# Copying the longest caches in 23 large pieces instead of 89 small ones

## The chip, the cores and the metric

The kernel runs as one program on one core of a Trainium2 chip. The metric is the time of one execution on the device in microseconds (us), given as the median of three runs. The profile shows one further execution, taken by the hardware profiler, with the start and the duration of every instruction, the granted clock of TensorE, and the packets of the core's 16 DMA engines.

## The reference

One step of a one-layer decoder, for a prompt of 512 tokens and for 8 samples of one token each:

```python
h = modulate(rms_norm(x, g_pre_mix), shift_m, scale_m)      # shift, scale, gate = silu(c) @ w_ada
u, q, k, v, z_pool, z_att = jnp.split(h @ w_in, IN_SPLITS, axis=-1)
...
k_ext = jnp.concatenate([k_hist, k_g], axis=1)              # samples: cache rows, then the new row
new_kv.append(k_ext[:, -keep:])
new_kv.append(v_ext[:, -keep:])
...
mix = (jax.nn.sigmoid(z_pool) * y_pool + jax.nn.sigmoid(z_att) * y_att) @ w_out
x = x + gate_m * rms_norm(mix, g_post_mix)
h = modulate(rms_norm(x, g_pre_ffn), shift_f, scale_f)
hu_ext = jnp.concatenate([conv_hist, h @ w_up], axis=1)
...
x = x + gate_f * rms_norm(ffn, g_post_ffn)
```

There are three attention groups with caches of 128, 512 and 2048 rows for each of the 8 samples, a row being 512 floats. Every cache is an output too, shifted by one row: rows 1 to the last move down by one, and the new token's row is put at the end. For the group of 2048 rows that is 2047 x 512 floats for each sample, 33.5 MB for the keys and as much for the values. Nothing computes on these copied rows; they only have to be in place at the end.

## The kernel before

All the large products go through one routine. A weight matrix is cut into 150 units of 128 x 1024 floats (512 KB): 60 "pair" units (4 pairs of heads, k = 0 to 14 in each) for `w_in`, then 2, 8 and 4 units for the pooling maps and the two projections, 8 "out" units for `w_out`, 44 "up" units for `w_up` and 24 "down" units for `w_down`. For each unit n:

- SyncE (SP) issues the load of the unit into `raw`, a ring of four buffers (`unit`, L321 to L325). The load waits until the buffer's last unit, n - 4, has been split.
- ScalarE (ACT) makes `w_hi` from `raw` (`split`, L640), and VectorE (DVE) then makes `w_lo` (L879). Both are rings of two, so that the split of unit n waits for TensorE (PE) to end unit n - 2.
- PE does 48 matmuls (L1274) with the two halves, and ACT or DVE moves the result out of `acc`.

Every engine runs a fixed list in the order in which it is written. SP's list holds every DMA of the kernel, so that all share one queue: loads of units, loads of the modulation weights `w_ada` (`ada_load`, L337, 1 MB each), stores, and the shifted copies of the caches (`copy`, L348), which go from HBM to HBM. The copies of the 2048-row group are cut in 89 pieces; a place for a piece stands behind 9 of the 15 units of each pair (k = 1, 3, 4, 6, 7, 9, 10, 12, 13; places 0 to 35), behind each of the 44 up units (places 36 to 79) and behind every second of the first 18 down units (places 80 to 88). At each place SP issues two DMAs, one for keys and one for values, each of 8 samples x 16 stretches x 736 floats (368 KB). The 512-row group has 16 such pieces (4088 bytes a row) and the 128-row group 4; both stand between the pair units too. Nothing but the end of SP's list waits for `copy_done`.

Two spots of these lists come up again below. In the first pair PE takes `w_ada` slot 8 (tile `ada_first`, "ada 0" in `TURN`) between unit 2 and unit 3, and SP issues that load behind unit 4's, so behind places 0, 1 and 2. And behind the out units ACT's list reads so (DVE's has `split` and the sum of squares in the same order):

```python
for m in range(8):
    s = ("out", m)
    done(act, ("out", m, 0))
    split(N["out", m, 0] + 2)
    act.activation(halves(mixT[:, m, :]), of(s), ACT.Copy, scale=0.5)
    if m >= 2:
        act.wait_ge(ssqd, m - 1)
    act.activation(halves(sq[:, m % 2, :]), of(s), ACT.Square, scale=0.5).then_inc(free(s), 1)
root(2)
```

At m = 7 the unit that is split there is the second up unit, and what follows are the last tile's copy and square and the root of the norm on which the whole second half of the layer waits.

Of the kernel before, what the change touches and what calls it, by code (L numbers as in the profile page):

```python
# [85 lines left out]
def program(nc, ins, outs):  # L86
# [5 lines left out]
    with ExitStack() as ctx:  # L92
        def sem(name):
            return ctx.enter_context(nc.semaphore(name))
# [210 lines left out]
        silu_zeroed, copy_done, rows_done = sem("silu_zeroed"), sem("copy_done"), sem("rows_done")  # L305
# [14 lines left out]
        def _(sp):  # L320
# [16 lines left out]
                sp.dma_start(ada_slot(s)[:, :, :], block_of(w_ada, ADA[s] * 2 * P, 2 * P)).then_inc(ada_in[s % 8], 16)  # L337

            def shifted(g, kv):
                j, n = ((4, 1016), (16, 1022), (89, 736))[g]  # L340
                a = caches[g][kv][0].rearrange("b l s d -> b (l s d)")[:, DA:]
                o = outs["new"][g][kv][1][0].rearrange("b l s d -> b (l s d)")[:, 0:(WINS[g] - 1) * DA]
                return tuple(x.rearrange("b (e j n) -> b e j n", e=16, n=n) for x in (o, a)), j

            def copy(g, j):
                for kv in range(2):
                    (o, a), _ = shifted(g, kv)
                    sp.dma_start(o[:, :, j:j + 1, :], a[:, :, j:j + 1, :]).then_inc(copy_done, 16)  # L348
# [47 lines left out]
            def beside(n):  # L396

                p, k = divmod(n, NU)
                if p < PAIRS:
                    if k in (1, 3, 4, 6, 7, 9, 10, 12, 13):  # L400
                        copy(2, p * 9 + (1, 3, 4, 6, 7, 9, 10, 12, 13).index(k))
                    if k in (0, 2, 5, 11):
                        copy(1, p * 4 + (0, 2, 5, 11).index(k))
                    if k == 8:
                        copy(0, p)
                    if k == 11:
                        store_v(p, 0)
                    if k == 12:
                        store_k(p, 0)
                    if k == 13:  # L410
                        store_k(p, 1)
                    if k == 14:
                        store_v(p, 1)
                    if k == (2 if p else 4):
                        ada_load(SADA + NA * p)
                    if k == 7:
                        ada_load(SADA + NA * p + 1)
                    if k == 10:
                        if p == 0:
                            sp.wait_ge(hist_turned, 1)  # L420
                            sp.wait_ge(vec_turned, 1)
                        ada_load(SADA + NA * p + 2)
# [115 lines left out]
            sp.wait_ge(rows_done, 16 * (2 + CONV_TAIL))  # L538
            sp.wait_ge(new_rows, 16 * 2 * NG)
            sp.wait_ge(tail_stored, 32)  # L540
            sp.wait_ge(copy_done, 16 * 2 * (89 + 16 + 4))
            for i in range(2):
                sp.wait_ge(k_out[i], 16 * PAIRS * NG // 2)
            for g in range(NG):
# [1176 lines left out]
```

## Time and profile before

| | before |
|---|---|
| median of 3 runs | 1147.38 us (1146.67 to 1148.69) |
| profiled execution, its own time | 1149.04 us |
| its span, first to last instruction | 1147.2 us |
| PE busy | 1062.7 us (93%) |
| mean granted clock of TensorE | 0.949 |
| DMA, all queues | 216.01 MB, mean 188 GB/s |

The profiled execution is 1.7 us above the median; 1.8 us of its time lie outside the span. A busy PE is not a PE at its peak, since matmuls are pipelined; what counts for a change are the stretches in which PE waits, and for what.

### The profile page before, as it was taken

To read this page: it belongs to the slowest core of one execution; us is meant where nothing else is said; L and a number is where in the kernel's file an instruction comes from. 1 tells how busy PE (TensorE), PEld (TensorE's weight loads), DVE (VectorE), ACT (ScalarE), POOL (GpSimd) and SP (SyncE) were. 2 spreads that over 40 slices of the span, in tenths; PEclk is the share of its full clock that TensorE was granted. 3 is DMA by queue.
4 is the path that set the end of the run, shared out by engine and by line. 5 is a ranking of instruction groups with operands and counts; after the bars stand their busy time and mean duration, and the time that the engine had idled before them with its cause. 6 is when DMAs were issued, how large, how long until landed. Compare 5 with 4: busy or idle time off the path is not lost.

```text
span 1147.2 us, 20596 instructions
## 1 busy us (share of the span) xinstructions
PE 1062.7 (93%) x8653; PEld 994.6 (87%) x8653; DVE 485.5 (42%) x884; ACT 417.5 (36%) x667; POOL 119.6 (10%) x165
## 2 busy tenths in 40 slices
PE   5879999999999999979989697399999999999996
PEld 3769999999999999967957696399999999999994
DVE  5413324322433243253733334755656565522224
ACT  5314422442244234335301233554444444422222
POOL 1000300030004000504501300300000000000000
PEclk8889999999999999979989898599999999999997
DMA  9877777757775775233752327156666666455312
GB/s 321 260 260 258 236 233 236 238 169 241 233 234 181 238 253 186 85 123 131 239 171 68 122 81 247 58 164 220 224 224 223 222 223 223 145 173 166 111 40 74
DMA packets 226856, 216.01 MB, mean 188 GB/s; under 512 B 6173, under 2 KB 191901, under 8 KB 226749
## 3 DMA queue, kind: packets, MB, share of 16 engines
q1 hardware_dynamic: 226765, 214.70, 57.3%
q8 instruction: 69, 1.13, 0.4%
q14 instruction: 22, 0.18, 0.0%
HBM read 207.27 MB, written 96.03 MB: 264 GB/s over the span
## 4 chain that ended last, share of the span: by engine, by line
PE 84%; SPq 5%; DVE 4%; ACT 2%; POOL 2%; issue 1%; DMA 1%; ACTq 0%; POOLq 0%; DVEq 0%
PE acc L1274 72%; SPq L348 2%; PE psT L1566 2%; PE psS L1438 2%; PE psT L1452 2%; SPq L337 1%; PE psS L1318 1%; POOL tha L621 1%; DMA ada_first<-in_w_ada 1%; POOL ssq L581 1%; PE psS L1426 1%; PE psT L1466 1%; SPq L325 1%; PE psS L1424 1%; PE psS L1542 1%
## 5 line engine op out<-in xcount | busy, mean ns | idle before, releaser
L1274 PE MATMUL acc<-act_hi,w_hi 128*128 128x260 f32 x1824 | 380.7, 290 | 22.8 <-DVE act_lo L1123 7.2
L1274 PE MATMUL acc<-act_hi,w_lo 128*128 128x260 f32 x1824 | 372.1, 286 | 0.0
L1274 PE MATMUL acc<-act_lo,w_hi 128*128 128x260 f32 x1824 | 372.0, 286 | 0.0
L879 DVE TENSOR_TENSOR w_lo<-raw,w_hi 128x1024 fp32r<-128x1024 f32 x150 | 191.8, 1279 | 381.7 <-ACT w_hi L640 381.1
L1274 PEld LDWEIGHTS acc<-act_hi,w_hi 128*128 128x128 f32 x1824 | 286.4, 192 | 32.5 <-issue 24.1
L1274 PEld LDWEIGHTS acc<-act_lo,w_hi 128*128 128x128 f32 x1824 | 286.4, 192 | 0.0
L1274 PEld LDWEIGHTS acc<-act_hi,w_lo 128*128 128x128 f32 x1824 | 286.2, 192 | 0.0
L640 ACT ACTIVATE w_hi<-raw 128x1024 fp32r<-128x1024 f32 x150 | 157.0, 1047 | 207.7 <-PE acc L1274 189.2
L1274 PE MATMUL acc<-g_hi,w_hi 128*128 128x260 f32 x352 | 71.0, 283 | 0.0
L1274 PE MATMUL acc<-g_hi,w_lo 128*128 128x260 f32 x352 | 70.8, 282 | 0.0
L1274 PE MATMUL acc<-g_lo,w_hi 128*128 128x260 f32 x352 | 70.6, 282 | 0.0
L829 ACT ACTIVATE he<-acc 128x520 f32<-128x520 f32 x44 | 26.7, 607 | 86.8 <-PE acc L1274 86.8
L1274 PEld LDWEIGHTS acc<-g_lo,w_hi 128*128 128x128 f32 x352 | 54.3, 188 | 0.0
L1274 PEld LDWEIGHTS acc<-g_hi,w_hi 128*128 128x128 f32 x352 | 54.2, 188 | 0.0
L1274 PEld LDWEIGHTS acc<-g_hi,w_lo 128*128 128x128 f32 x352 | 54.2, 188 | 0.0
L695 ACT ACTIVATE S<-S,stat 128x256 f32<-128x256 f32 (+1 forms) x64 | 31.2, 489 | 41.8 <-DVE stat L1002 41.8
L1249 DVE TENSOR_TENSOR cv<-cv,hsc 128x8 f32<-128x8 f32 x44 | 7.6, 174 | 88.8 <-ACT cv L830 88.8
L588 POOL COPY u_tail<-uT 128x46 f32<-128x46 f32 x4 | 0.9, 225 | 418.1 <-ACT uT L721 418.1
L718 ACT ACTIVATE qkvT<-acc 128x520 f32<-128x520 f32 x16 | 17.4, 1090 | 65.6 <-PE acc L1274 65.6
L629 POOL COPY hu_tail<-he 128x10 f32<-128x10 f32 x44 | 9.1, 207 | 259.8 <-ACT cv L830 259.8
L830 ACT ACTIVATE cv<-acc,vec 128x520 f32<-128x520 f32 x44 | 34.3, 780 | 0.0
L615 POOL TENSOR_TENSOR cached<-cached,qB 128x2048 f32<-128x2048 f32 x6 | 27.6, 4597 | 60.1 <-ACT qB L766 60.1
(248 smaller groups left out, 1126.1 us busy)
## 6 DMA issues: line engine op xcount, KB each, us to landing
out_k_sample<-in_cache_k_w SPq DMA_DIRECT2D x89, 368.0 KB
out_v_sample<-in_cache_v_w SPq DMA_DIRECT2D x89, 368.0 KB
raw<-in_w_in SPq DMA_DIRECT2D x60, 512.0 KB, 6.5
raw<-in_w_up SPq DMA_DIRECT2D x44, 512.0 KB, 5.4
ada_mid<-in_w_ada SPq DMA_DIRECT2D x11, 1024.0 KB, 10.2
ada_first<-in_w_ada SPq DMA_DIRECT2D x9, 1024.0 KB, 10.2
raw<-in_w_down SPq DMA_DIRECT2D x16, 512.0 KB, 4.1
out_k_sample<-in_cache_k_w SPq DMA_DIRECT2D x16, 511.0 KB
```

Of the source, the lines that this page charges most:

```text
L348: sp.dma_start(o[:, :, j:j + 1, :], a[:, :, j:j + 1, :]).then_inc(copy_done, 16)
L615: pool.tensor_tensor(kS[i][:, :, :], kS[i][:, :, :], qB[i % 2][:, :, :], ALU.mult).then_inc(prod_done, 1)
L640: act.activation(w_hi[:, n % HL, 0:unit_cols(n)], raw[:, n % RAW, 0:unit_cols(n)], ACT.Copy).then_inc(hi_ready, 1)
L695: act.activation(S[:, t % 2, h, lo:], S[:, t % 2, h, lo:], ACT.Exp, bias=stat[:, j // 4, 0, h, j % 4:j % 4 + 1], scale=-1.0, accum_out=sta ...
L718: act.activation(by_class(qkvT[:, k, :]), in_time(of(s)), ACT.Copy, scale=scale).then_inc(free(s), 1)
L829: act.activation(halves(he[half][m][:, 2:2 + TC]), of(s), ACT.Copy)
L830: act.activation(halves(cv[half][m][:, :]), of(s), ACT.Identity, bias=bc, scale=w2).then_inc(free(s), 1)
L879: dve.tensor_tensor(w_lo[:, n % HL, 0:cols], raw[:, n % RAW, 0:cols], w_hi[:, n % HL, 0:cols].bitcast(F32), ALU.subtract).then_inc(lo_read ...
L1274: ins_ = pe.matmul(acc[b][:, half, 0:HALF], w, x[:, t, half * HALF:(half + 1) * HALF], start=first and i == 0 and j == 0, stop=last and i ...
L1438: ins_ = pe.matmul(psO[64 * h:64 * h + 64, :], v, PT[:, t % 2, (2 * h + c) * P:(2 * h + c + 1) * P], start=c == (1 if i == 0 else 0), stop ...
L1452: ins_ = pe.transpose(blk(psT[:, 0:512], 2 * h + c), blk(S[:, (t - 1) % 2, h, :], c), ident[:, :])
L1566: ins_ = pe.matmul(psT[0:NB * NS, 512:1024], prT[:, g, at:at + NB * NS], vS[i][:, j, :], start=i == 0 and j == 0, stop=i == 5 and j == 3)
```

## The change

The 2047 rows of each sample are now cut in 23 pieces for each of the 16 stretches, 2848 floats (11392 bytes) instead of 736 (2944 bytes). A piece is issued at every fourth of the 89 places: 9 among the pair units, 11 among the up units and 3 among the down units. The other places issue nothing. The bytes copied are the same, and no other instruction is changed.

```diff
             def shifted(g, kv):
-                j, n = ((4, 1016), (16, 1022), (89, 736))[g]
+                j, n = ((4, 1016), (16, 1022), (23, 2848))[g]
...
             def copy(g, j):
+
+                if g == 2:
+                    if j % 4:
+                        return
+                    j = j // 4
                 for kv in range(2):
                     (o, a), _ = shifted(g, kv)
                     sp.dma_start(o[:, :, j:j + 1, :], a[:, :, j:j + 1, :]).then_inc(copy_done, 16)
...
-            sp.wait_ge(copy_done, 16 * 2 * (89 + 16 + 4))
+            sp.wait_ge(copy_done, 16 * 2 * (23 + 16 + 4))
```

SP's list in the first pair, before, from place 0 to the load of `w_ada` slot 8 (`out_k2048_sample` and `out_v2048_sample` are the copied keys and values of the 2048-row group, 512 those of the 512-row group; `raw` is a unit's load):

```order
L348 DMA out_k2048_sample<-in_cache_k_w2048 8x16x736
L348 DMA out_v2048_sample<-in_cache_v_w2048 8x16x736
L348 DMA out_k512_sample<-in_cache_k_w512 8x16x1022
L348 DMA out_v512_sample<-in_cache_v_w512 8x16x1022
L325 DMA raw_53<-in_w_in 128x8x128
L348 DMA out_k2048_sample<-in_cache_k_w2048 8x16x736
L348 DMA out_v2048_sample<-in_cache_v_w2048 8x16x736
L325 DMA raw_53<-in_w_in 128x8x128
L348 DMA out_k2048_sample<-in_cache_k_w2048 8x16x736
L348 DMA out_v2048_sample<-in_cache_v_w2048 8x16x736
L337 DMA ada_first2_78<-in_w_ada 128x8x256
```

The same stretch of SP's list now:

```order
L353 DMA out_k2048_sample<-in_cache_k_w2048 8x16x2848
L353 DMA out_v2048_sample<-in_cache_v_w2048 8x16x2848
L353 DMA out_k512_sample<-in_cache_k_w512 8x16x1022
L353 DMA out_v512_sample<-in_cache_v_w512 8x16x1022
L325 DMA raw_53<-in_w_in 128x8x128 x2
L337 DMA ada_first2_78<-in_w_ada 128x8x256
```

The pairs at places 1 and 2 are gone, and the one at place 0 has the bytes of almost four: ahead of the two unit loads (units 3 and 4) and of the `w_ada` load.

SP's list where the up units begin, before (the last two `w_ada` loads, then the up units' loads with a pair of copies behind each):

```order
L337 DMA ada_last0_86<-in_w_ada 128x8x256
L337 DMA ada_last1_87<-in_w_ada 128x8x256
L325 DMA raw_53<-in_w_up 128x8x128
L348 DMA out_k2048_sample<-in_cache_k_w2048 8x16x736
L348 DMA out_v2048_sample<-in_cache_v_w2048 8x16x736
L325 DMA raw_53<-in_w_up 128x8x128
L348 DMA out_k2048_sample<-in_cache_k_w2048 8x16x736
L348 DMA out_v2048_sample<-in_cache_v_w2048 8x16x736
```

And now:

```order
L337 DMA ada_last0_86<-in_w_ada 128x8x256
L337 DMA ada_last1_87<-in_w_ada 128x8x256
L325 DMA raw_53<-in_w_up 128x8x128
L353 DMA out_k2048_sample<-in_cache_k_w2048 8x16x2848
L353 DMA out_v2048_sample<-in_cache_v_w2048 8x16x2848
L325 DMA raw_53<-in_w_up 128x8x128 x4
L353 DMA out_k2048_sample<-in_cache_k_w2048 8x16x2848
L353 DMA out_v2048_sample<-in_cache_v_w2048 8x16x2848
```

The first large piece (place 36) now stands between the first and the second up unit's load; then four loads follow with nothing between them.

## Rows read from the trace of the kernel before

**Rows 1.** Page, part 4: the chain that ended last, share by engine

```profile
PE 84%; SPq 5%; DVE 4%; ACT 2%; POOL 2%; issue 1%; DMA 1%; ACTq 0%; POOLq 0%; DVEq 0%
```

**Rows 2.** Waits, whole kernel: us in total, times, longest

```profile
ACT w_hi L640 <- DMA raw<-in_w_in: 11.9, 4, 4.7
...
PE psS L1318 <- DMA ada_first<-in_w_ada: 13.7, 5, 7.1
...
ACT w_hi L640 <- DMA raw<-in_w_up: 6.6, 1, 6.6
```

**Rows 3.** Timelines of ACT and PE, 57 to 70 us: start, us, instruction, [idle before]

```profile
57.76 1.06 ACT L640 ACTIVATE w_hi<-raw 128x1024 fp32r<-128x1024 f32 x1 [4.66 <-DMA raw<-in_w_in]
62.94 1.06 ACT L640 ACTIVATE w_hi<-raw 128x1024 fp32r<-128x1024 f32 x1 [4.13 <-DMA raw<-in_w_in]
...
69.55 1.93 PE L1318 MATMUL psS<-ada_first,siluT 128*32 128x256 f32 x16 [7.07 <-DMA ada_first<-in_w_ada]
```

**Rows 4.** DMA view, window 722.7 to 725.4 us, in which only copies run

```profile
DMA packets 187, 0.51 MB, mean 189 GB/s; under 512 B 14, under 2 KB 14, under 8 KB 187
...
q1 hardware_dynamic: 187, 0.51, 46.7%
```

**Rows 5.** DMA view, window 587.7 to 587.9 us: one packet of 57344 bytes

```profile
DMA packets 2, 0.06 MB, mean 287 GB/s; under 512 B 1, under 2 KB 1, under 8 KB 1
...
q1 hardware_dynamic: 2, 0.06, 66.4%
```

**Rows 6.** Timeline of SP, 44 to 59 us: DMA issues, duration of the issue

```profile
44.16 8.22 SPq L348 DMA_DIRECT2D out_k_sample<-in_cache_k_w  x1
52.42 0.68 SPq L348 DMA_DIRECT2D out_v_sample<-in_cache_v_w  x1
...
58.47 0.67 SPq L337 DMA_DIRECT2D ada_first<-in_w_ada  x1
```

**Rows 7.** Timeline of SP at 693 us: issue of the second up unit's load

```profile
692.98 0.47 SPq L325 DMA_DIRECT2D raw<-in_w_up  x1
```

**Rows 8.** DMA views of windows at 693, 80, 861, 1025 us: us to landing

```profile
raw<-in_w_up SPq DMA_DIRECT2D x1, 512.0 KB, 8.8
...
raw<-in_w_in SPq DMA_DIRECT2D x1, 512.0 KB, 11.4
...
raw<-in_w_up SPq DMA_DIRECT2D x1, 512.0 KB, 5.9
...
raw<-in_w_down SPq DMA_DIRECT2D x1, 512.0 KB, 4.6
```

**Rows 9.** Timeline, all engines, 703 to 707 us

```profile
703.63 1.06 ACT L640 ACTIVATE w_hi<-raw 128x1024 fp32r<-128x1024 f32 x1 [4.13 <-PE acc L1274]
...
705.87 0.69 DVE L1197 TENSOR_TENSOR ssq<-ssq,sq 128x520 f32<-128x520 f32 x1
...
706.61 1.86 PE L1340 MATMUL acc<-ones,ssq 128*128 128x1 f32 x10 [1.55 <-DVE ssq L1197]
```

**Rows 10.** Timelines of SP and ACT, windows at 80, 861 and 1025 us

```profile
80.07 3.52 SPq L325 DMA_DIRECT2D raw<-in_w_in  x1
...
100.02 1.07 ACT L640 ACTIVATE w_hi<-raw 128x1024 fp32r<-128x1024 f32 x1
...
861.12 0.37 SPq L325 DMA_DIRECT2D raw<-in_w_up  x1
...
875.49 1.06 ACT L640 ACTIVATE w_hi<-raw 128x1024 fp32r<-128x1024 f32 x1
881.25 1.06 ACT L640 ACTIVATE w_hi<-raw 128x1024 fp32r<-128x1024 f32 x1
...
1025.22 4.69 SPq L325 DMA_DIRECT2D raw<-in_w_down  x2
...
1043.03 1.06 ACT L640 ACTIVATE w_hi<-raw 128x1024 fp32r<-128x1024 f32 x1 [3.26 <-PE acc L1274]
```

**Rows 11.** The chain in order of time: a unit at half clock, one at full clock

```profile
71.48 7.82 PE acc L1274 x48
79.64 5.83 PE acc L1274 x48
```

## The prediction

> **What bounds the kernel now.** I read the chain that ended last first: PE holds 84% of it [rows 1]. The kernel is a line of PE work, and a change to copies that nothing reads can matter only where PE, or an engine that PE waits for, stands waiting for a DMA. The view of waits gives those places: ACT waited for a unit's load five times in 150 splits, and PE for a `w_ada` load five times, once for 7.1 us [rows 2]. So almost every load is early, and the two questions are what the change does at the few that are not, and whether it eats the margin of others.
>
> The 7.1 us wait is at 62 to 70 us: PE has ended unit 2 and stands until `w_ada` slot 8 has landed at 69.5 [rows 3]. The splits of units 3 and 4 just before it (57.76 and 62.94) also began when their loads landed [rows 3]. In this stretch the queue is full and loads land in the order of SP's list.
>
> **What a copy costs the queue.** In a stretch in which only copies of 736 floats run, 0.51 MB go in 2.7 us with 46.7% of 16 engines' time used [rows 4]: half the engines carry the copies, at 189 GB/s. The 173 packets that are not tiny (187 less 14) use 0.467 x 16 x 2.7 = 20.2 us of engine time, so 116 ns for one of 2944 bytes. A DMA has 8 x 16 such packets, 16 for each of 8 engines: 1.86 us, and 3.7 us for the keys and values of one place. As a test: from the landing of unit 3's load to that of unit 4's there is one such pair and one load, 5.18 us [rows 3], which leaves 1.5 us for 512 KB on 16 engines.
>
> Packets of 11392 bytes don't occur before. Below them are those of 2944 (25.4 bytes a ns), above one of 57344: 66.4% of 16 x 0.2 us is 2.12 us, or 27.0 bytes a ns [rows 5]. The straight line between them gives 116 + 2004 x 8448/54400 = 427 ns, so 6.8 us a DMA and 13.7 us a pair. Bounds: four old pairs, 14.8 us, and the rate of the largest packet, 13.5 us. I take 13.7, since a line between two measured packet sizes needs only that cost grows evenly. Over the whole program the copying gets 1.2 us cheaper for each four places, but nothing waits for its end: the last piece is issued with six down units still to go.
>
> A rule speaks against taking bytes as the price. The Trainium skill, in "DMA: Bandwidth & Descriptors", section "Anatomy of one DMA — SWDGE (gpsimd) path", gives each DMA a fixed cost of about 2.0 us beside its bytes at 436 GB/s, a fit for transfers that GpSimd issues. By that, an estimate, eight small DMAs take 23 us and two large ones 11. Rows 3 disagree for copies queued from SP: two of them and a load together take 5.18 us. I go by the rows.
>
> **First place, the wait for `w_ada` slot 8.** Ahead of it stood three pairs (places 0, 1, 2), 11.1 us; now there is one of 13.7. It lands 2.5 us later, at 72.1, and PE's wait grows from 7.1 to 9.6 us. Unit 3's load lands 13.7 - 3.7 = 9.9 us later, at 67.7; its split takes some 2.3 us and is done before 72. Term: **+2.5** (2.3 to 3.7 by the bounds of the large pair). PE runs at half clock for some time after such a wait: the unit after it took 7.82 us, a later one 5.83 [rows 11]. A longer wait could make that stretch longer or shorter by up to those 2 us; I take nothing.
>
> **Second place, the first large piece of the up units.** Place 36 stands between the loads of the first and second up unit. The second was issued at 692.98 [rows 7] and landed 8.8 us later [rows 8], at 701.8. ACT split it at 703.63, when PE had ended the last out unit [rows 9]: 1.8 us of margin. With the large pair ahead it lands 9.9 us later, at 711.7. The split stands in ACT's list ahead of the last out tile's copy and square, and in DVE's ahead of the sum of squares (705.87), for which PE's sum at 706.61 waited [rows 9]; the norm, the modulation and the first up unit follow from it. The four unit buffers don't help: the weights of this unit are not needed before the norm is done, but its split blocks what the norm needs. Term: 9.9 - 1.8 = **+8.1** (7.9 to 9.3). The first up unit's load stands ahead of the piece and is not touched, and the loads behind it have the whole norm to land.
>
> **Everything else should be covered.** Removing 132 DMA issues gives nothing: SP waits for free buffers anyway. Where a large piece stands ahead of a load, the load loses up to 9.9 us of margin. The tightest: unit 8 of the first pair, issued at 80.07, landed 11.4 later, split at 100.02 [rows 8, 10], a margin of 8.5 us. Ahead of it are now two large pairs for five small, 27.3 - 18.6 = 8.8 us more, and PE is 2.5 later: 2.3 us are left (1.1 by the dearer pair). Among the up units a load issued at 861.12 landed 5.9 later and was split at 881.25: 14.2 us, of which 4.3 stay. Among the down units, 1025.22 + 4.6 against 1043.03: 13.2, of which 3.3 stay [rows 8, 10]. Four up units take 4 x 5.76 = 23.0 us (splits at 875.49 and 881.25 [rows 10]), and the queue's work in them is 13.7 + 4 x 1.5 = 19.7, so each piece is drained before the next. If this cover goes, ACT's list stalls once for each piece.
>
> **Sum.** 2.5 + 8.1 = 10.6 us. The profiled execution would go from 1149.04 (span 1147.2) to about 1159.6; the median of the runs is 1.7 us lower, so I forecast 1147.4 + 10.6 = **1158.0**. By the bounds of the price it is 10.2 to 13.0 more, and 2 us either way for the clock behind the first wait: 1155.6 to 1162.4.
>
> **Rivals.**
> - *Issues, not bytes, set the start: faster.* From 44.16 to 58.47 SP does little but issue four copies, one of them for 8.22 us [rows 6]. If that is a price of each DMA, some 13 us fall away ahead of slot 8 with those four, the 7.1 us wait is gone, and the second up load is as early as before: 1147.4 - 7.1 = 1140.3. It decides if a large copy is issued and landed in about the time of a small one. Against it: the next copy was issued in 0.68 us [rows 6], so the 8.22 look like waiting for room, and 5.18 us for a pair and a load is what their bytes take. The skill's fixed cost, above, would push this way too. Chance 0.06.
> - *No change.* Loads pass the copies, since half the engines carry none, and land as before: 1147.4. Against it: half of each load needs the engines of the copies, and the landings in rows 3 fit the sum. Chance 0.07.
> - *Only one of the two waits.* If the second were hidden, 1149.9; if the first were, 1155.5. Chance 0.08.
> - *The margins break.* If a large pair takes 18 us instead of 13.7, each of the two terms grows by 4.3, unit 8 stalls by some 2 and the 11 up pieces begin to stall at the edge of their 4.3 us: 1169 and upward, by a few us for each us more. For it: no packet of this size was seen in a full queue. Chance 0.13.
>
> **Chances and range.** The forecast has 0.66, with 1155.6 to 1162.4 as its own range. To leave out no more than 2 in 10, I take in the upper single-wait case and the edge of broken margins: 1153.5 to 1163.5. About 0.2% (2.3 us) is what a measurement of this kernel can tell from no change. Faster by more than that: 0.06. Within it: 0.07. Slower: 0.87.
>
> **What would show it.** Right: PE's wait ahead of slot 8 is 9 to 10 us; ACT's split at the second up unit waits some 8 us for `raw<-in_w_up`, and the sum on PE stands near 717 instead of 706.6; the stretch from the first up unit to the end is as long as before; no further waits of ACT for loads. Wrong: unit 8 or the up units show waits of ACT for DMAs (price too low), or the second up unit's load lands before PE ends the last out unit (order not kept).

## The result and the profile after

The changed kernel takes **1160.06 us** (median of 4 runs, 1158.56 to 1160.98) against 1147.77 for the kernel before on the same chip: ratio 1.0107, 95% interval 1.0091 to 1.0123, so 10.4 to 14.1 us slower. Timed again beside later experiments it was at 1.0099 (1.0078 to 1.0120). The forecast was 1158.0, with 1153.5 to 1163.5 as its range.

The profiled execution of the changed kernel is the fastest of its four (1158.56 us, span 1156.7); that of the kernel before (1149.04) lies above its four timed runs (1146.67 to 1148.69). The two profiles therefore differ by 9.5 us, not by 12.3. The line numbers of the profile are five higher than before: the copies are L353, the split L645 (`w_hi`) and L884 (`w_lo`), the units' matmuls L1279, PE's first `w_ada` matmul L1323, PE's sum of the squares L1345.

From the page of the changed kernel, the chain that ended last (share of the span by engine, then by engine and line):

```profile
PE 83%; DVE 5%; DMA 3%; ACT 3%; POOL 2%; SPq 2%; issue 1%; ACTq 0%; POOLq 0%; DVEq 0%
PE acc L1279 71%; PE psT L1571 2%; DMA ada_first<-in_w_ada 2%; DMA raw<-in_w_up 2%; PE psS L1443 2%; PE psT L1457 2%; PE psS L1323 1%; POOL tha L626 1%; SPq L325 1%; POOL ssq L586 1%; PE psS L1431 1%; PE psT L1471 1%; PE psS L1333 1%; PE psS L1547 1%; PE psS L1429 1%
```

Two DMAs now stand in the chain with 2% each: a `w_ada` load of the start, and an up unit's load. The view of waits gives their places (us in total, times, longest; the rows that answer to [rows 2]):

```profile
ACT w_hi L645 <- DMA raw<-in_w_up: 19.4, 2, 13.6
...
ACT w_hi L645 <- DMA raw<-in_w_in: 16.9, 5, 14.2
...
PE psS L1323 <- DMA ada_first<-in_w_ada: 15.9, 4, 9.2
```

Each longest wait has grown: PE's for `w_ada` from 7.1 to 9.2, ACT's for an in unit from 4.7 to 14.2, ACT's for an up unit from 6.6 to 13.6. The timelines of SP, ACT and PE at the two places (start, us, instruction, idle before and what ended it):

```profile
41.45 20.63 SPq L325 DMA_DIRECT2D raw<-in_w_in  x2
...
67.27 1.06 ACT L645 ACTIVATE w_hi<-raw 128x1024 fp32r<-128x1024 f32 x1 [14.17 <-DMA raw<-in_w_in]
...
71.77 1.93 PE L1323 MATMUL psS<-ada_first,siluT 128*32 128x256 f32 x16 [9.23 <-DMA ada_first<-in_w_ada]
...
101.72 1.06 ACT L645 ACTIVATE w_hi<-raw 128x1024 fp32r<-128x1024 f32 x1 [0.20 <-DMA raw<-in_w_in]
...
693.82 13.40 SPq L325 DMA_DIRECT2D raw<-in_w_up  x2
...
712.73 1.06 ACT L645 ACTIVATE w_hi<-raw 128x1024 fp32r<-128x1024 f32 x1 [13.65 <-DMA raw<-in_w_up]
...
715.71 2.29 PE L1345 MATMUL acc<-ones,ssq 128*128 128x1 f32 x10 [10.27 <-DVE ssq L1202]
```

Against [rows 3], unit 3's split is 9.5 us later (67.27) and PE's start on slot 8 is 2.2 us later (71.77). Against [rows 9], the split of the second up unit is 9.1 us later (712.73), and so is PE's sum, which waits for DVE's sum of squares (715.71). ACT's 13.65 us of idling there are not all loss: [rows 9] show 4.13 us of it that ended when PE did. The load that ACT waited for, and the one for unit 3, in the DMA views of the windows at 693.8 and 41.4 (KB, us to landing):

```profile
raw<-in_w_up SPq DMA_DIRECT2D x1, 512.0 KB, 18.8
...
raw<-in_w_in SPq DMA_DIRECT2D x1, 512.0 KB, 25.8
```

The first took 8.8 us before [rows 8]. From the up units to the end of that stage nothing waits; the view by windows (us, busy time and count of each engine, granted clock of PE as a share of full speed, DMA share, GB/s):

```profile
757.00:1010.00 253.00, 253.00 (x2108) 253.00 (x2107) 147.93 (x219) 123.37 (x176) 9.11 (x44) 1.00 0.60 205
...
65.50:75.60 10.10, 3.83 (x25) 2.57 (x26) 3.39 (x4) 2.11 (x2) 0.00 (x0) 0.50 0.89 279
```

PE is busy for all of 757 to 1010 at full clock, so ten of the eleven large pieces among the up units cost nothing. The second row is the stretch around PE's restart at the start, at a granted clock of 0.50, the lower of the two levels (1.2 GHz).

ACT's splits of unit 59 (the last pair unit), 82 and 84 (the first and the third up unit) and 149 (the last unit) divide the 9.5 us between the two profiles. First the four splits before, then the four after:

```profile
477.90 1.05 ACT L640 ACTIVATE w_hi<-raw 128x1024 fp32r<-128x1024 f32 x1
...
697.46 1.06 ACT L640 ACTIVATE w_hi<-raw 128x1024 fp32r<-128x1024 f32 x1 [6.56 <-DMA raw<-in_w_up]
...
748.62 1.06 ACT L640 ACTIVATE w_hi<-raw 128x1024 fp32r<-128x1024 f32 x1
...
1113.26 0.84 ACT L640 ACTIVATE w_hi<-raw 128x768 fp32r<-128x768 f32 x1 [3.71 <-PE acc L1274]
```

```profile
479.20 1.05 ACT L645 ACTIVATE w_hi<-raw 128x1024 fp32r<-128x1024 f32 x1
...
697.04 1.06 ACT L645 ACTIVATE w_hi<-raw 128x1024 fp32r<-128x1024 f32 x1 [5.76 <-DMA raw<-in_w_up]
...
758.13 1.06 ACT L645 ACTIVATE w_hi<-raw 128x1024 fp32r<-128x1024 f32 x1
...
1122.78 0.84 ACT L645 ACTIVATE w_hi<-raw 128x768 fp32r<-128x768 f32 x1 [3.71 <-PE acc L1279]
```

Up to unit 59 the changed kernel loses 1.3 us; from there to unit 82 it is 1.7 us shorter; from 82 to 84 it loses 9.9; from 84 to 149 both take 364.6 us. No place for a piece lies between units 59 and 82, and the 1.7 us are not shown to come from the change: over the 13 traces of this case the stretch from 59 to 82 takes 216.5 to 220.4 us, and those with large pieces before it (217.8 to 220.4) lie on both sides of those with small ones (218.8 to 219.6). Units 15 to 59 take 323.35 us in every trace, and units 84 to 149 364.6 us in every trace but that of the kernel with two pieces at a time, below; behind unit 149 both profiles take 33.9. So whatever the copies cost falls ahead of unit 15 or around the second up unit.

### The profile page after: what moved, and what is told of

It reads as the page before. It is cut to its first block, busy times and chain, and to the rows that moved or that the text cites. A ratio compares the mean times of both kernels' runs of the same rounds, so it can differ in the third digit from the quotient of the medians.

```text
span 1156.7 us, 20464 instructions
## 1 busy us (share of the span) xinstructions
PE 1061.1 (92%) x8653; PEld 993.3 (86%) x8653; DVE 485.2 (42%) x884; ACT 417.7 (36%) x667; POOL 119.8 (10%) x165
## 4 chain that ended last, share of the span: by engine, by line
PE 83%; DVE 5%; DMA 3%; ACT 3%; POOL 2%; SPq 2%; issue 1%; ACTq 0%; POOLq 0%; DVEq 0%
PE acc L1279 71%; PE psT L1571 2%; DMA ada_first<-in_w_ada 2%; DMA raw<-in_w_up 2%; PE psS L1443 2%; PE psT L1457 2%; PE psS L1323 1%; POOL tha L626 1%; SPq L325 1%; POOL ssq L586 1%; PE psS L1431 1%; PE psT L1471 1%; PE psS L1333 1%; PE psS L1547 1%; PE psS L1429 1%
## 5 line engine op out<-in xcount | busy, mean ns | idle before, releaser
L1279 PE MATMUL acc<-act_hi,w_hi 128*128 128x260 f32 x1824 | 380.5, 290 | 22.7 <-DVE act_lo L1128 7.2
L1279 PE MATMUL acc<-act_lo,w_hi 128*128 128x260 f32 x1824 | 372.3, 286 | 0.0
L1279 PE MATMUL acc<-act_hi,w_lo 128*128 128x260 f32 x1824 | 372.3, 286 | 0.0
L884 DVE TENSOR_TENSOR w_lo<-raw,w_hi 128x1024 fp32r<-128x1024 f32 x150 | 191.7, 1279 | 398.0 <-ACT w_hi L645 397.3
L1279 PEld LDWEIGHTS acc<-act_hi,w_hi 128*128 128x128 f32 x1824 | 286.1, 192 | 32.2 <-issue 24.2
L1279 PEld LDWEIGHTS acc<-act_lo,w_hi 128*128 128x128 f32 x1824 | 286.6, 192 | 0.0
L1279 PEld LDWEIGHTS acc<-act_hi,w_lo 128*128 128x128 f32 x1824 | 286.5, 192 | 0.0
L645 ACT ACTIVATE w_hi<-raw 128x1024 fp32r<-128x1024 f32 x150 | 156.9, 1046 | 220.6 <-PE acc L1279 184.2
L1279 PE MATMUL acc<-g_hi,w_hi 128*128 128x260 f32 x352 | 71.0, 283 | 0.0
L1279 PE MATMUL acc<-g_hi,w_lo 128*128 128x260 f32 x352 | 70.8, 282 | 0.0
L1279 PE MATMUL acc<-g_lo,w_hi 128*128 128x260 f32 x352 | 70.6, 282 | 0.0
L1279 PEld LDWEIGHTS acc<-g_lo,w_hi 128*128 128x128 f32 x352 | 54.3, 188 | 0.0
L1279 PEld LDWEIGHTS acc<-g_hi,w_hi 128*128 128x128 f32 x352 | 54.2, 188 | 0.0
L1279 PEld LDWEIGHTS acc<-g_hi,w_lo 128*128 128x128 f32 x352 | 54.2, 188 | 0.0
## 6 DMA issues: line engine op xcount, KB each, us to landing
ada_mid<-in_w_ada SPq DMA_DIRECT2D x11, 1024.0 KB, 10.7
ada_first<-in_w_ada SPq DMA_DIRECT2D x9, 1024.0 KB, 10.2
```

The costliest lines, as they stand in the source:

```text
L645: act.activation(w_hi[:, n % HL, 0:unit_cols(n)], raw[:, n % RAW, 0:unit_cols(n)], ACT.Copy).then_inc(hi_ready, 1)
L884: dve.tensor_tensor(w_lo[:, n % HL, 0:cols], raw[:, n % RAW, 0:cols], w_hi[:, n % HL, 0:cols].bitcast(F32), ALU.subtract).then_inc(lo_read ...
L1279: ins_ = pe.matmul(acc[b][:, half, 0:HALF], w, x[:, t, half * HALF:(half + 1) * HALF], start=first and i == 0 and j == 0, stop=last and i ...
```

## Experiments

The theory: a copy costs the queue its bytes, and what is lost is lost at two places, where a load behind a large piece is late. Its rivals: that large transfers as such are the harm; that only one place counts; that the places are a detail and the harm lies along the whole program. Each was timed beside the kernel before on one chip, and its ratio is to that one; three chips were used, so two experiments are compared by their ratios or by their traces. An edit is one to the changed kernel, unless the text says that it is one to the kernel before.

**Large pieces only in the first part, and only from the up units on.** Both are edits to the kernel before; for the second, `j < 36` becomes `j >= 36`.

```diff
+                n = 1
+                if g == 2 and j < 36:
+                    if j % 4:
+                        return
+                    n = min(4, 89 - j)
...
+                    sp.dma_start(o[:, :, j * w:(j + n) * w], a[:, :, j * w:(j + n) * w]).then_inc(copy_done, 16)
```

> Large pieces (four places, 2944 floats) among the pair units alone; small ones from the up units on. Theory: the first wait's term alone, +2.5 us (+1.3 as the changed kernel's trace has it, with the clock's help): 1149 to 1150.5; the split of the second up unit doesn't wait. Rival (the loss comes from the whole pair phase, in which loads lose margin): most of the 12 us, 1155 or more.

> Small pieces among the pair units, large ones (2944 floats) from the up units on. Theory: the second place's term alone, +8.1 and 0.4 for the somewhat larger piece: 1156 to 1157; PE's wait for slot 8 stays 7.1 us. Rival (the large pieces of the start are the costly ones): 1148 to 1151.

Measured: 1151.52 us for the first part alone, 1.0041 (1.0025 to 1.0057), and 1156.85 for the second, 1.0090 (1.0071 to 1.0108). That is +4.6 and +9.9 us; the two add up to 14.5, and their intervals to 11 to 19, which holds the 12.3 of the whole; the 10.9 of its second timing lies at the edge. The first came out 1 us above what was expected. Timelines of the first kernel:

```profile
72.81 1.94 PE L1325 MATMUL psS<-ada_first,siluT 128*32 128x256 f32 x16 [12.63 <-DMA ada_first<-in_w_ada]
...
705.14 1.06 ACT L647 ACTIVATE w_hi<-raw 128x1024 fp32r<-128x1024 f32 x1 [3.64 <-PE acc L1281]
```

and of the second:

```profile
69.97 1.94 PE L1325 MATMUL psS<-ada_first,siluT 128*32 128x256 f32 x16 [9.95 <-DMA ada_first<-in_w_ada]
...
711.01 1.06 ACT L647 ACTIVATE w_hi<-raw 128x1024 fp32r<-128x1024 f32 x1 [12.77 <-DMA raw<-in_w_up]
```

Each kernel has one of the two delays and not the other. The length of PE's wait in brackets is a poor measure, as the second kernel shows: it waits 9.95 us for a load that is there at about the same time as before (69.97), because PE was done sooner (with unit 2 at 60.0 instead of 62.5 us). The moment of the restart is what passes on.

**The one piece between the first two up units, behind the second load instead.**

```diff
+                    moved = {37: 9}
+                    if j in moved:
+                        j = moved[j]
+                    elif j % 4 or j in (36,):
```

> The changed kernel with one difference: the large piece of place 36 stands behind the second up unit's load instead of ahead of it. Theory (the piece delays that load, and its split stands ahead of the norm's work in ACT's list): the split begins when PE ends the last out unit, its 13.7 us wait for the load is gone, and the time falls by 8 to 9 us, to 1151 to 1152. Rival (large pieces slow the whole up stage, or the queue as a whole): the time stays within 2 us of 1160.

Measured: 1149.99, 1.0027 (1.0015 to 1.0038). Against the changed kernel's +12.3 one place in the list gives back 9 us; the time is 1 us below what was expected. Its timeline has no DMA at the split, and PE's sum is where it was in [rows 9]:

```profile
703.55 1.06 ACT L649 ACTIVATE w_hi<-raw 128x1024 fp32r<-128x1024 f32 x1 [4.41 <-PE acc L1283]
...
706.53 1.85 PE L1349 MATMUL acc<-ones,ssq 128*128 128x1 f32 x10 [1.55 <-DVE ssq L1206]
```

**The old small pieces, four places at once.** An edit to the kernel before: the transfers stay, and only where they stand is that of the change.

```diff
+                if g == 2 and j % 4:
+                    return
+                for i in range(j, min(j + 4, 89) if g == 2 else j + 1):
```

> The pieces have 736 floats as before, but are issued four at a time at every fourth place, where the changed kernel issues one large piece. Theory (what counts is how many bytes stand ahead of a load): as slow as the changed kernel, and 1 to 4 us more, since four small pairs take 14.8 us of the queue and one large 13.7, which counts at the first wait, at unit 8 and at the second up unit: 1161 to 1164. Rival (the size of a DMA or of its packets is what costs): back at 1148, within 2 us.

Measured: 1161.4, 1.0128 (1.0106 to 1.0149), no better than the large ones. Timelines:

```profile
74.28 1.93 PE L1321 MATMUL psS<-ada_first,siluT 128*32 128x256 f32 x16 [12.16 <-DMA ada_first<-in_w_ada]
...
716.67 1.06 ACT L643 ACTIVATE w_hi<-raw 128x1024 fp32r<-128x1024 f32 x1 [13.67 <-DMA raw<-in_w_up]
```

So it is the place, not the size of the transfer. This also weighs the fixed cost of a DMA once more: slot 8 is reached 2.5 us later than with two large DMAs (71.77), where six DMAs more stand ahead of it; the bounds of the forecast (14.8 against 13.7 us) said 1.1. By the Trainium skill's 2.0 us for each ("DMA: Bandwidth & Descriptors", "Anatomy of one DMA — SWDGE (gpsimd) path"), a fit for GpSimd's transfers, it would be some 12, an estimate, if that were time in the queue; the section itself puts most of the 2.0 us down to completion. The trace shows nothing of that size for copies queued from SP: six DMAs more, which also carry 3% more bytes, cost 2.5 us, or 0.4 for each. Slot 8 is reached between 70.37 and 72.81 in the five traces with the large piece at place 0, so this is known to about 0.2 either way.

**46 pieces of half the size, at every second place.**

```diff
-                j, n = ((4, 1016), (16, 1022), (23, 2848))[g]
+                j, n = ((4, 1016), (16, 1022), (46, 1424))[g]
...
-                    if j % 4:
+                    if j % 2 and j != 87:
```

> 46 pieces of 1424 floats at every second place. The theory is that a copy costs the queue its bytes and that only the place ahead of w_ada slot 8 and the place between the first two up units count. By the straight line of the prediction a packet of 5696 bytes takes 222 ns, so a pair 7.1 us. At the start two such pairs stand for three small ones: slot 8 lands 14.2 - 11.1 = 3.1 us later. At the second place the second up unit's load lands 7.1 - 3.7 = 3.4 us later, of which 1.8 us are margin: 1.6. Together about 4.7 us over the kernel before: 1151 to 1153.5. The rival, that it is large packets as such that hurt, puts it near the kernel before (1147 to 1149) or, if any coarser piece already does the whole harm, at 1158 and more.

Measured: 1152.65, 1.0056 (1.0037 to 1.0075): +5.1 us by the medians and +6.4 (4.2 to 8.6) by the ratio, where the theory's sum was 4.7. Both cases of the rival are out. That half the size costs less than half of 12.3, as the sum has it, the runs can't tell. In the trace slot 8 is reached 4.2 us later than before (3.1 expected), and units 82 to 84 take 1.5 us more (1.6 expected). Its timelines:

```profile
73.80 1.51 PE L1323 MATMUL psS<-ada_first,siluT 128*32 128x256 f32 x12 [12.04 <-DMA ada_first<-in_w_ada]
...
705.56 1.06 ACT L645 ACTIVATE w_hi<-raw 128x1024 fp32r<-128x1024 f32 x1 [5.20 <-DMA raw<-in_w_up]
```

**The first large piece elsewhere.** Place 0's piece is issued at place 26, at place 3 (with the loads of unit 6), or at place 26 with the piece of place 36 moved as above.

```diff
+                    moved = {26: 0}
+                    if j in moved:
+                        j = moved[j]
+                    elif j % 4 or j in (0,):
```

> The changed kernel, with the large piece of place 0 issued at place 26 (behind the 14th unit of the third pair), so that no piece of the longest caches stands ahead of the load of slot 8. Theory: that load lands 13.7 us sooner, at 58, before PE has ended unit 2; the wait of 9.2 us is gone, and unit 8 keeps some 6 us of margin: 1160 less 9 to 11 is 1149 to 1151. The split of the second up unit still waits some 13 us. Rival (the wait has another cause, such as SP's issue of the large DMA): within 2 us of 1160.

> The changed kernel, with the large piece of place 0 issued at place 3 (behind unit 6), so behind the load of slot 8 but still ahead of unit 8's load, as in the changed kernel. Theory (bytes ahead of a load, whatever their order): PE's wait for slot 8 is gone, but unit 8's load lands at 101 to 102 as in the changed kernel, PE now comes for it some 9 us sooner, and ACT's split of unit 8 waits 8 to 10 us: 1158 to 1161. Rival (the order at slot 8 is all that counts): 1149 to 1151, as with the piece far behind.

> The changed kernel with both pieces moved: place 0's to place 26, and place 36's behind the second up unit's load. Theory: both waits gone, 1150.0 (with the up piece alone moved) less 9 to 11: 1139 to 1141, faster than the kernel before at 1146.9. Rival (the two waits share a cause, or the gain at the start is given back at a later load): 1146 to 1150.

Measured, in that order: 1147.67, 0.9999 (0.9984 to 1.0015); 1158.67, 1.0100 (1.0072 to 1.0128); and **1138.07**, 0.9921 (0.9897 to 0.9946), which is faster than both kernels. The first, its timelines and its view of the window 65.5 to 75.6:

```profile
61.26 1.07 PE L1327 MATMUL psS<-ada_first,siluT 128*32 128x256 f32 x16
...
702.02 1.06 ACT L649 ACTIVATE w_hi<-raw 128x1024 fp32r<-128x1024 f32 x1 [12.68 <-DMA raw<-in_w_up]
```

```profile
65.50:75.60 10.10, 10.10 (x87) 9.81 (x86) 1.31 (x2) 3.08 (x4) 0.00 (x0) 1.00 0.70 234
```

PE goes from unit 2 to `w_ada` without a wait, 10.5 us earlier than in the changed kernel; 1.2 us of that are there because in this execution PE had ended unit 2 sooner (at 61.3 instead of 62.5). The split of unit 15 comes 12.3 us earlier (143.54 against 155.84). The clock gives the 1.8 us between: where the changed kernel had 0.50, it is 1.00. The timed gain is 12.4 us against the first timing of the change and 11.5 against the second, where 9 to 11 were expected. Unit 8's load had no margin left (it landed at 89.14 and was split at 89.16), where 6 us were expected; that cost nothing. The second kernel has no wait for slot 8 either, but its time is that of the change, for the wait has moved to a later load:

```profile
82.57 1.06 ACT L649 ACTIVATE w_hi<-raw 128x1024 fp32r<-128x1024 f32 x1 [4.31 <-DMA raw<-in_w_in]
...
101.03 1.06 ACT L649 ACTIVATE w_hi<-raw 128x1024 fp32r<-128x1024 f32 x1 [12.97 <-DMA raw<-in_w_in]
```

The wait for unit 8 (12.97) is longer than the 8 to 10 us expected; units 5 to 15 take 85.3 us here and 74.3 in every other trace, 11 us more. The third has neither delay:

```profile
63.91 1.07 PE L1327 MATMUL psS<-ada_first,siluT 128*32 128x256 f32 x16
...
695.54 1.06 ACT L649 ACTIVATE w_hi<-raw 128x1024 fp32r<-128x1024 f32 x1 [3.91 <-PE acc L1283]
```

**The kernel before with its first three small pairs at place 26.** An edit to the kernel before, which asks whether that gain needs the large pieces.

```diff
+                if g == 2 and j < 3:
+                    return
+                for i in (26, 0, 1, 2) if g == 2 and j == 26 else (j,):
```

> The kernel before with pieces of 736 floats; those of places 0, 1 and 2 are issued at place 26, behind its own. Theory: slot 8 lands 11 us sooner, at 58.4, PE's 7.1 us wait is gone and some of the half-clock stretch behind it: 1146.9 less 7 to 9 is 1138 to 1140; so the large piece has no part in that gain. Rival (the gain of moved pieces needs the large DMAs, by their fewer issues): 1145 or more.

Measured: 1138.74, 0.9922 (0.9900 to 0.9944). It doesn't: with either size the time is the same once no piece of the longest caches stands ahead of slot 8. The small pair at place 36 is still ahead of the second up load here, and the split there waits for PE, not for the load. Its timelines:

```profile
62.92 1.07 PE L1321 MATMUL psS<-ada_first,siluT 128*32 128x256 f32 x16
...
693.61 1.06 ACT L643 ACTIVATE w_hi<-raw 128x1024 fp32r<-128x1024 f32 x1 [4.13 <-PE acc L1277]
```

So the 9 us below the kernel before come from the wait, and the slow stretch behind it, that the kernel before had itself; the size of the pieces has no part in them.

**Two large pieces at a time among the up units.** In the changed kernel the margins of the up units held, so nothing there tests what they are.

```diff
+                    if j % 4 or j in (36, 44, 52, 60, 68):
+                        return
+                    pieces = (j // 4 - 1, j // 4) if j in (40, 48, 56, 64, 72) else (j // 4,)
```

> In the up units two large pieces at every eighth place (40, 48, 56, 64, 72), and place 36 empty; the start as in the changed kernel. The margin step of the prediction says that a load behind copies has 14.2 us beside one small pair, so two large pairs (27.4 us, 23.7 more than a small one) leave ACT's split waiting 23.7 - 14.2 = 9.5 us at each of the five places, the first perhaps less because buffers are full after the norm. That is 38 to 47 us, on about 1150 without place 36: 1188 to 1197, with waits of ACT for raw<-in_w_up of 8 to 11 us each. The rival, that the loads are carried past the copies by the engines that copy nothing and the margin was never used, gives 1150 and no such waits.

Measured: 1182.63, 1.0307 (1.0282 to 1.0333). Against the 1149.99 of the kernel whose place 36 is moved that is 32.6 us, less than the 38 to 47 expected. Its timelines of ACT and PE, and in the DMA view one of the late loads (issued at 792.2) and a window of 5 us in which only large copies run:

```profile
821.51 1.06 ACT L647 ACTIVATE w_hi<-raw 128x1024 fp32r<-128x1024 f32 x1 [9.05 <-DMA raw<-in_w_up]
...
875.22 1.06 ACT L647 ACTIVATE w_hi<-raw 128x1024 fp32r<-128x1024 f32 x1 [8.01 <-DMA raw<-in_w_up]
930.11 1.06 ACT L647 ACTIVATE w_hi<-raw 128x1024 fp32r<-128x1024 f32 x1 [8.78 <-DMA raw<-in_w_up]
983.84 1.06 ACT L647 ACTIVATE w_hi<-raw 128x1024 fp32r<-128x1024 f32 x1 [7.75 <-DMA raw<-in_w_up]
...
823.88 0.80 PE L1281 MATMUL acc<-act_hi,w_hi 128*128 128x260 f32 x2 [6.97 <-DVE w_lo L886]
...
877.59 0.80 PE L1281 MATMUL acc<-act_hi,w_hi 128*128 128x260 f32 x2 [5.93 <-DVE w_lo L886]
...
932.48 0.80 PE L1281 MATMUL acc<-act_hi,w_hi 128*128 128x260 f32 x2 [6.70 <-DVE w_lo L886]
...
986.21 0.80 PE L1281 MATMUL acc<-act_hi,w_hi 128*128 128x260 f32 x2 [5.67 <-DVE w_lo L886]
```

```profile
raw<-in_w_up SPq DMA_DIRECT2D x1, 512.0 KB, 29.3
...
DMA packets 100, 1.06 MB, mean 212 GB/s; under 512 B 7, under 2 KB 7, under 8 KB 7
...
q1 hardware_dynamic: 100, 1.06, 50.1%
```

There are four stalls, not five: place 40 falls in the norm, where the load behind it has time. The load took 29.3 us where 5.9 + 23.7 = 29.6 were forecast. But PE stands for 6.97 us, 2.1 us less than ACT's 9.05, and so at each of the four: a split is made ahead of PE's need, and ACT's lateness uses that lead up first. The view by windows of the same kernel shows what the wait costs beside itself:

```profile
824.00:827.00 3.00, 3.00 (x14) 3.00 (x15) 1.83 (x4) 2.53 (x4) 0.21 (x1) 0.50 0.81 235
```

For 3 us behind the first wait PE is at the lower level, 14 matmuls in the time of some 25 (at full clock two take 0.24 us). PE's four waits make 25.3 us, and units 84 to 149 take 397.9 us instead of 364.6, 33.2 more: each stall costs some 2 us beside its wait. The rival, that loads get past the copies on other engines, is out.

**The changed kernel once more.**

> The changed kernel once more, timed beside the other two on one chip. The forecast sum was +10.6 us and the first timing +12.3; the parts timed singly, with large pieces only before or only from the up units, gave +4.6 and +9.9. If the parts are independent the whole is 12 to 14.5 over the kernel before, 1159 to 1162; if the start's term is only what its profile shows, 1.3 us, the whole is 9 to 11: 1156 to 1158.5. Its slot 8 should again land near 72 and the second up unit be split near 712.

Measured: 1158.44 against 1147.55, 1.0099 (1.0078 to 1.0120): +10.9 us. Its timeline repeats the two places:

```profile
71.78 1.94 PE L1323 MATMUL psS<-ada_first,siluT 128*32 128x256 f32 x16 [9.47 <-DMA ada_first<-in_w_ada]
...
711.50 1.06 ACT L645 ACTIVATE w_hi<-raw 128x1024 fp32r<-128x1024 f32 x1 [12.68 <-DMA raw<-in_w_up]
```

This time is in the second case and the first timing (+12.3) in the first; each interval reaches into both, so the timings don't decide. The traces do better, below.

## Why the prediction was right

- **Loads and copies land in the order of SP's list: right.** Moving one piece behind a load takes that load's wait away (place 36), or brings the wait to the next load that has no margin (place 0's piece at place 3).
- **The price of a large pair, 13.7 us: right.** The window of large copies alone, above, gives 0.501 x 16 x 5 us over the 93 packets that are not tiny: 431 ns for a packet, 427 forecast. Unit 3's split came at 67.27, 67.7 forecast.
- **First place, +2.5 us: the mechanism right, the size within what can be told.** Slot 8 was reached 2.2 us later. In the profiled pair less than that is left at the next unit, as PE's first unit behind the restart was shorter than in [rows 11] (in both, that unit is at half clock only up to 76 us); the chain of the changed kernel in order of time:

```profile
73.70 6.89 PE acc L1279 x48
80.94 5.83 PE acc L1279 x48
```

  The second of these starts 1.3 us later than before, not 2.2. Over all traces with these lists up to slot 8 (five with the large piece at place 0, two with small ones) slot 8 is reached 2.1 us later on the mean (70.37 to 72.81 against 69.55 and 69.97), and unit 15 is split 1.8 us later. The timed value, with the second place mended, is 3.1 us (1.7 to 4.4), and 4.6 (2.9 to 6.5) with large pieces in the first part alone. The prediction took nothing for the clock, with 2 us either way; all but the last lie within that.
- **Second place, +8.1 us: the mechanism right, the size some 1 us low.** In the profiled pair nothing of the start's 1.3 us was left here: the first up unit was split at 697.04 against 697.46. So this place took 9.5 us: the 9.1 by which PE's sum is later and the 0.4 by which PE came to it sooner. Over the traces, the splits of units 82 and 83 lie 14.73 to 15.69 us apart in the five with a large piece between their loads and 5.69 to 6.46 in the six with a small pair or none, 8.9 between the means. Timed, it is 9.9 (8.1 to 12.4) with large pieces from the up units on alone, and 9.2 by the kernel that moves the one piece (12.3 - 3.1). The split blocking ACT's list ahead of the norm's square is shown by that kernel: without the late load PE's sum stands where it stood (706.53). One reason for the low figure is the margin: the 1.8 us were read from one trace, and in the two others with a small pair here the load landed 1.2 and 0.95 us ahead of its split. The sign that was named, a wait of "some 8 us", leaves out that ACT idled 4.13 us for PE there already [rows 9]; the whole wait was 13.65.
- **Margins: they held, by other sizes.** Unit 8's forecast 2.3 us were all used (a wait of 0.20 at 101.72): its load landed 10.2 us later than before, not 8.8, and PE was 1.3 later, not 2.5. By the letter that wait is one of the prediction's own signs of being wrong, a price too low; it cost nothing, since units 5 to 15 took 74.30 us in both profiles. The up units kept 4.65 us or more (4.3 forecast), the down units 3.65 (3.3). What the forecast left out is the lead of a split over PE's need, 2.1 us, which the kernel with two pieces at a time brought out; it makes the real cover larger.
- **The sum, 10.6 us.** Timed 12.3 (10.4 to 14.1) and 10.9 (8.9 to 13.8). By the traces it is 1.8 + 8.9, and in the profiled pair 0.4 more between the splits of units 83 and 84 (45.40 us against 44.99): some 11. So the sum is nearer than its terms, since the first was a little high and the second low. The 1.7 us between the first timing and the sum are no more than the spread of runs (the kernel before ranged from 1142.2 to 1150.4 over all chips); in the traces the spread lies ahead of unit 2, whose split comes at 49.5 to 52.9, and between units 59 and 82. What moves these two stretches stays open. Of the rivals, faster issues, no change and one place alone are out by the runs; broken margins come with pairs twice as large.

## What to carry to other kernels

Ahead of making transfers larger, look at what is queued behind them: in one queue a bulk copy of T us takes T from the loads behind it, until the queue has drained, and costs where that load's margin (landing to first use, and the consumer's lead over PE) is less than T. Only two of 23 places cost anything here, and moving those two pieces turned +12 us into -9. The -9 was there for the small pieces too: moving the first three pairs of the kernel before gave the same, so the gain is of the order and not of the size. If a wait moved rather than vanished, as with the piece at place 3, the next load in the queue without margin names the new place.

## What the runs showed of the hardware

- A wait of PE costs more than its length: behind a wait of 7 us the granted clock was 0.50 (the lower level, 1.2 GHz) for 3 us, and four waits of 25.3 us in all cost 33.2. At the start, PE's first matmul on slot 8 and the split of unit 5 lie 7.9 to 8.0 us apart in the four traces without a wait for slot 8, and 9.5 to 10.7 in the nine with one.
- PE's restart at 71.77 instead of 69.55 did not lengthen the slow stretch: it ended near 75.7 in both profiles, and the later restart had less of it (6.89 us for a unit against 7.82). That is no fixed moment: over the nine traces with this wait the full clock came back between 73.7 and 79.2 us. Why is not settled.
- Packets of 11392 bytes in a full queue took 431 ns, as the straight line between 116 ns (2944 bytes) and 2.12 us (57344 bytes) says, on half of the engines: 50.1% of 16 engines' time and 212 GB/s.
